# Reordering the head loops of a delta-rule recurrence on TensorE

**Profile.** How to read it: one execution, slowest core, us unless ns; L and a number is a source line. 1 busy time by engine, 2 the same in 40 slices (tenths; PEclk the granted TensorE clock), 3 DMA queues, 4 the chain that set the end, 5 groups by cost and what they waited for, 6 DMA issues and landing times. The chain is left out here.

```text
span 3357.7 us, 45032 instructions
## 1 busy us (share of the span) xinstructions
PE 2753.9 (82%) x16239; PEld 2330.0 (69%) x16239; DVE 1217.6 (36%) x1745; ACT 530.9 (16%) x958; POOL 551.1 (16%) x475
## 2 busy tenths in 40 slices
PE   4793688876399898777977799996769999999985
PEld 3781677774283343336956699996669999999984
DVE  3228533333426555300281011111235244253343
ACT  2112111110016511100032010000111011010012
POOL 1210100010010000121100022121144233242330
PEclk8896888886699999898987699998979999999997
DMA  3130800010310164575104411112011111111111
GB/s 116 45 134 0 273 4 1 0 18 13 125 47 0 44 177 148 157 239 176 45 14 167 139 39 40 47 30 91 13 38 42 40 44 40 49 44 40 43 36 61
DMA packets 248361, 236.44 MB, mean 70 GB/s; under 512 B 21784, under 2 KB 238593, under 8 KB 246418
## 3 DMA queue, kind: packets, MB, share of 16 engines
q1 hardware_dynamic: 196356, 167.98, 16.2%
q10 hardware_dynamic: 48816, 58.47, 5.3%
q0 software_dynamic: 3072, 8.39, 0.8%
HBM read 211.51 MB, written 45.11 MB: 76 GB/s over the span
## 5 line engine op out<-in xcount | busy, mean ns | idle before, releaser
L129 PE MATMUL ps<-ml,fu_wh 128*128 128x352 f32 (+1 forms) x1056 | 346.1, 328 | 47.0 <-POOL fu_wl L123 47.0
L131 PE MATMUL ps<-mh,fu_wl 128*128 128x352 f32 (+1 forms) x1056 | 345.7, 327 | 0.0
L130 PE MATMUL ps<-mh,fu_wh 128*128 128x352 f32 (+1 forms) x1056 | 345.5, 327 | 0.0
L123 POOL TENSOR_TENSOR fu_wl<-fu_wt,fu_wh 128x1024 fp32r<-128x1024 f32 (+2 forms) x76 | 179.3, 2359 | 378.6 <-DVE fu_wh L118 378.6
L129 PEld LDWEIGHTS ps<-ml,fu_wh 128*128 128x128 f32 x1056 | 199.1, 189 | 47.5 <-POOL fu_wl L123 47.5
L129 PE MATMUL ps<-mx_l,wgh 128*128 128x352 f32 (+1 forms) x576 | 196.4, 341 | 23.8 <-DMA mx_l<-scr_xl 23.8
L130 PEld LDWEIGHTS ps<-mh,fu_wh 128*128 128x128 f32 x1056 | 199.7, 189 | 0.0
L131 PEld LDWEIGHTS ps<-mh,fu_wl 128*128 128x128 f32 x1056 | 198.9, 188 | 0.0
L129 PE MATMUL ps<-al,fu_wh 128*128 128x384 f32 x528 | 176.3, 334 | 26.9 <-POOL al L123 26.9
L131 PE MATMUL ps<-mx_h,wgl 128*128 128x352 f32 (+1 forms) x576 | 189.8, 330 | 0.0
L130 PE MATMUL ps<-mx_h,wgh 128*128 128x352 f32 (+1 forms) x576 | 189.8, 329 | 0.0
(11 more groups left out here) (435 smaller groups left out, 5565.8 us busy)
## 6 DMA issues: line engine op xcount, KB each, us to landing
fu_wt<-in_w_up SPq DMA_DIRECT2D x44, 512.0 KB, 3.8
bs_kp<-in_cache_sb_k SPq DMA_DIRECT2D x144, 128.0 KB, 2.3
out_win_sample<-in_cache_win SPq DMA_DIRECT2D x8, 2040.0 KB, 37.8
bs_kp<-in_cache_sb_k ACTq DMA_DIRECT2D x112, 128.0 KB, 2.4
bs_vp<-in_cache_sb_v SPq DMA_DIRECT2D x96, 128.0 KB, 3.4
bs_vp<-in_cache_sb_v ACTq DMA_DIRECT2D x96, 128.0 KB, 3.1
wgt<-in_w_in SPq DMA_DIRECT2D x24, 512.0 KB, 4.1
fu_wt<-in_w_down SPq DMA_DIRECT2D x24, 384.0 KB, 3.4
```

The lines of the kernel that those rows point to most:

```text
L123: return eng.tensor_tensor(dst.bitcast(F32R), x, xh, ALU.subtract)
L129: nc.tensor.matmul(out, wh, xl, start=start, stop=False)
L130: nc.tensor.matmul(out, wh, xh, start=False, stop=False)
L131: return nc.tensor.matmul(out, wl, xh, start=False, stop=stop)
```

**Timings so far.**

| | before |
|---|---|
| median of 3 runs | 3362.65 us (3359.41 to 3363.13) |
| profiled execution, own time | 3359.41 us |
| its span, first to last instruction | 3357.7 us |
| mean granted TensorE clock | 0.893 |
| PE busy | 2753.9 us (82%), 16239 passes |
| DVE busy | 1217.6 us (36%) |
| ACT busy | 530.9 us (16%) |
| POOL busy | 551.1 us (16%) |
| the delta-rule prompt part | about 350 to 742 us of the span |
| the delta-rule sample part | about 742 to 815 us of the span |

**Reference program.**

```python
A_HEADS = 6
HEAD_DIM = 64
...
    def step(S, inp):
        r_t, w_t, k_t, v_t, kk_t, a_t = inp
        sa = jnp.einsum('bhvk,bhk->bhv', S, -kk_t)
        S = (S * w_t[:, :, None, :] + sa[..., None] * (kk_t * a_t)[:, :, None, :]
             + v_t[..., None] * k_t[:, :, None, :])
        return S, jnp.einsum('bhvk,bhk->bhv', S, r_t)
```

**Patch.**

`HEADS` has `e` outside and `p` inside now, so the three heads of one half come first and then the three of the other. This order holds in `pe_products` and `pe_level` too. In the y, state and output blocks of both parts the loops over heads are joined into one: a head's matmuls into the same PSUM cells stand behind each other, before the next head begins. `start=True` now marks each head's first matmul instead of the first of a bank. The matmuls, their operands and all waits are the same.

```diff
-HEADS = [(e, p, slice(HD * e, HD * e + HD)) for p in range(PAIRS) for e in range(2)]
+HEADS = [(e, p, slice(HD * e, HD * e + HD)) for e in range(2) for p in range(PAIRS)]
...
                 for e, p, rows in HEADS:
-                    nc.tensor.matmul(g.ps[:, e, p * HD:(p + 1) * HD], stg[rows, b, 1, p, :], st[rows, p, :],
-                                     start=(p == 0), stop=False, skip_group_check=True)
-                for e, p, rows in HEADS:
-                    mm = nc.tensor.matmul(g.ps[:, e, p * HD:(p + 1) * HD], ak[:, b, e, p, :],
-                                          tv[:, p, HD * e:HD * e + HD], start=False, stop=True, skip_group_check=True)
+                    out = g.ps[:, e, p * HD:(p + 1) * HD]
+                    nc.tensor.matmul(out, stg[rows, b, 1, p, :], st[rows, p, :], start=True, stop=False)
+                    mm = nc.tensor.matmul(out, ak[:, b, e, p, :], tv[:, p, HD * e:HD * e + HD], start=False, stop=True)
                 mm.then_inc(s["y"], 1)
...
                 for e, p, rows in HEADS:
-                    nc.tensor.matmul(g.ps[rows, 6 + e, p * HD:(p + 1) * HD], g.ident[rows, rows], st[rows, p, :],
-                                     start=(p == 0), stop=False, skip_group_check=True)
-                for e, p, rows in HEADS:
+                    out = g.ps[rows, 6 + e, p * HD:(p + 1) * HD]
                     hc = slice(HD * e, HD * e + HD)
-                    nc.tensor.matmul(g.ps[rows, 6 + e, p * HD:(p + 1) * HD], tk[:, p, hc], tv[:, p, hc],
-                                     start=False, stop=False, skip_group_check=True)
-                for e, p, rows in HEADS:
-                    hc = slice(HD * e, HD * e + HD)
-                    mm = nc.tensor.matmul(g.ps[rows, 6 + e, p * HD:(p + 1) * HD], tb[:, p, hc], um[:, e, p, :],
-                                          start=False, stop=True, skip_group_check=True)
+                    nc.tensor.matmul(out, g.ident[rows, rows], st[rows, p, :], start=True, stop=False)
+                    nc.tensor.matmul(out, tk[:, p, hc], tv[:, p, hc], start=False, stop=False)
+                    mm = nc.tensor.matmul(out, tb[:, p, hc], um[:, e, p, :], start=False, stop=True)
...
-            for p in range(PAIRS):
+            for e, p, rows in HEADS:
+                out = g.ps[0:TS, e, p * HD:(p + 1) * HD]
                 for b in range(NB):
-                    for e in range(2):
-                        rows = slice(HD * e, HD * e + HD)
-                        nc.tensor.matmul(g.ps[0:TS, e, p * HD:(p + 1) * HD], am[rows, p, b, :], s0[rows, p, b, :],
-                                         start=(p == 0 and b == 0), stop=False, skip_group_check=True)
-            for e, p, rows in HEADS:
-                mm = nc.tensor.matmul(g.ps[0:TS, e, p * HD:(p + 1) * HD], ak[:, 0, e, p, :],
-                                      tv[:, p, HD * e:HD * e + HD], start=False, stop=True, skip_group_check=True)
+                    nc.tensor.matmul(out, am[rows, p, b, :], s0[rows, p, b, :], start=(b == 0), stop=False)
+                mm = nc.tensor.matmul(out, ak[:, 0, e, p, :], tv[:, p, HD * e:HD * e + HD], start=False, stop=True)
             mm.then_inc(s["y"], 1)
```

More of the change, by code:

```diff
@@ L867, in sequential @@
                 for e, p, rows in HEADS:
-                    nc.tensor.matmul(g.ps[rows, 4 + e, p * P:(p + 1) * P], st[rows, p, :], stg[rows, b, 0, p, :],
-                                     start=(p == 0), stop=False, skip_group_check=True)
-                for e, p, rows in HEADS:
+                    out = g.ps[rows, 4 + e, p * P:(p + 1) * P]
                     hc = slice(HD * e, HD * e + HD)
[L872 to L876, removed]
+                    nc.tensor.matmul(out, st[rows, p, :], stg[rows, b, 0, p, :], start=True, stop=False)
+                    nc.tensor.matmul(out, tv[:, p, hc], rk[:, b, e, p, :], start=False, stop=False)
+                    mm = nc.tensor.matmul(out, um[:, e, p, :], rb[:, b, e, p, :], start=False, stop=True)
                 mm.then_inc(s["o"], 1)
@@ L1068, in _ @@
             eng.wait_ge(s["ue"], 1)
-            for p in range(PAIRS):
+            for e, p, rows in HEADS:
+                hc = slice(HD * e, HD * e + HD)
                 for b in range(NB):
[L1071 to L1081, removed]
+                    nc.tensor.matmul(g.ps[rows, e, p * TS + NQ * b:p * TS + NQ * b + NQ], s0[rows, p, b, :],
+                                     stg[rows, 0, 0, p, NQ * b:NQ * b + NQ], start=(b == 0), stop=False,
+                                     skip_group_check=True)
+                out = g.ps[rows, e, p * TS:(p + 1) * TS]
+                nc.tensor.matmul(out, tv[:, p, hc], rk[:, 0, e, p, :], start=False, stop=False, skip_group_check=True)
+                mm = nc.tensor.matmul(out, um[:, e, p, :], rb[:, 0, e, p, :], start=False, stop=True,
+                                      skip_group_check=True)
             mm.then_inc(s["o"], 1)
@@ L1084, in _ @@
             for e, p, rows in HEADS:
-                nc.tensor.matmul(g.ps[rows, 2 + 2 * p + e, :], g.ident[rows, rows], s0[rows, p].rearrange("k b v -> k (b v)"),
-                                 start=True, stop=False)
-            for e, p, rows in HEADS:
-                nc.tensor.matmul(g.ps[rows, 2 + 2 * p + e, :], tk[:, p, HD * e:HD * e + HD],
-                                 vx[:, e, p].rearrange("t b v -> t (b v)"), start=False, stop=False)
-            for e, p, rows in HEADS:
-                mm = nc.tensor.matmul(g.ps[rows, 2 + 2 * p + e, :], tb[:, p, HD * e:HD * e + HD],
-                                      ux[:, e, p].rearrange("t b v -> t (b v)"), start=False, stop=True)
+                out = g.ps[rows, 2 + 2 * p + e, :]
+                hc = slice(HD * e, HD * e + HD)
+                nc.tensor.matmul(out, g.ident[rows, rows], s0[rows, p].rearrange("k b v -> k (b v)"), start=True, stop=False)
+                nc.tensor.matmul(out, tk[:, p, hc], vx[:, e, p].rearrange("t b v -> t (b v)"), start=False, stop=False)
+                mm = nc.tensor.matmul(out, tb[:, p, hc], ux[:, e, p].rearrange("t b v -> t (b v)"), start=False, stop=True)
             mm.then_inc(s["o"], 1)
```

**Predicted.** PE, busy 82% of the span, was taken to bound the kernel. Eight prompt units at +12 us (+96) and the sample part's +20 on 3359.41 us gave 3475, or 3479 us for the median; range 3405 to 3520.

**Outcome.** New time over old: 1.0443, so slower.

The changed kernel took 3509.45 us (median of 4 runs, 3504.46 to 3512.13), and the kernel before, run beside it, 3361.03 us (3355.15 to 3363.13). The ratio is 1.0443, with a 95% interval from 1.0428 to 1.0457. The forecast was 3479 us, so the direction and the place were right and the price was 30 us short, inside the range.

A forecast was written before the change was run, and what follows sets the result against it.

The forecast's parts named there:

- What bounds the stage: Prompt recurrence, 427 to 742 us: the chain runs through every PE block, so time added to a block adds to the total.
- The reach of three passes: PE starts a pass of the other half past three waiting passes, not nine; products then grow 0.5 us per unit.
- Strict order: Rival for line 747's products: other-half passes start only behind all earlier ones, about 15 us more, 3494 us; chance 0.07.
- surviving pairs: Rival for the joined blocks: PE reaches past a whole head of K=128 passes, +0 to +5 us, 3365 us; chance 0.03.
- Every change is paid: Joined y, state and output blocks: each switch between K=64 and K=128 costs 0.11 us (high clock) or 0.16 (low).
- Free changes: Rival for the joined blocks: K changes between short runs cost nothing, only pairs are lost, 3430 us; chance 0.13.
- Which clock level holds: Prompt units: mostly the low clock, y half and half, giving +12 us per unit and +96 us for eight.
- all high: Lower bound for a prompt unit, every block at the high clock level: +3.1 us.
- all low: Upper bound for a prompt unit, every block at the low clock level: +15.9 us.
- The sample part: Its y block +6 us, output block +3.5, state block +10; together +8 to +38, taken +20 with rounding.
- The clock rival: Rival for prompt and sample blocks: high clock with free K changes, so not slower, 3360 us; chance 0.03.
- The range: Whole kernel: 3405 to 3520 us, cut from block bounds of 3396 and 3528.

The follow-up runs named there:

- the all-128 kernel: Changed kernel with the prompt part's state stored block by block with zeros, so all its matmuls there contract K=128, loops still joined: 3394.50 us, 1.0104.
- the version joined by pair: Kernel before, prompt loops joined by pairs of heads (both halves of each line in turn), 16 changes of K per unit instead of 4: 3385.48 us, 1.0090.
- The kernel with T and U joined: Kernel before with the new order of heads; lines 859 and 863, and 872 and 875, joined per head in the prompt part: 3391.53 us, 1.0091.

**Why the prediction was right, and what was mis-sized.**

- *What bounds the stage* held. PE goes through its blocks in turn, DVE and ACT do the same work, and what a block gained came out in the time. The rest of the program stayed within 2.8 us.
- *The reach of three passes* held. With the order of heads alone each burst of K=64 passes costs two turns more (0.89 to 1.16 us), and in the all-128 kernel the other half joins beside the last three passes. But it isn't what keeps pairs apart in the joined blocks. With the old order of heads only four passes of K=128 stand between a state term and the next one of the other half, and the state block is as long (6.16 us): no pass joined across a change of K. Strict order (3494 us) and surviving pairs (3365) fell with these runs. By the total alone strict order stood nearer to the 3509 us measured than the forecast did, and it took the kernel with the order alone (3373 us, where strict order wants 3430) to rule it out. With it fell the Trainium skill's strict start order ("TensorE: Matmul & The Clock Gate", Part 3, The mechanism) for these two-pass matmuls. The products grew from 39.9 to 45.8 us in eight units, 0.7 us each, where 0.5 was taken.
- *Every change is paid*: held. Free changes would have given 3430 us for the whole, and 3361 for the version joined by pair, which took 3385. The rule cited from the Trainium skill ("TensorEngine Tiling (Array Packing)", Tiling Modes, Key Properties), that a change of mode drains the engine, fits these traces: a change of K costs 0.14 us at the high level and 0.19 at the low one, after two passes as after twelve, and a change of M 0.19 us at the low level. I had taken 0.11 and 0.16. Over 30 added changes and eight units the 0.03 is 7 us.
- *Which clock level holds*: this is the term that was mis-sized. Between 3.1 us per unit (all high) and 15.9 (all low) I took 12, with y half and half and state and output not fully low. Measured were 122.2 / 8 = 15.3 us per unit. The state and output blocks took 16.2 us in every unit, where the all-low bound was 15.8 (measured +10.0, taken +8). The y block took 5.0 us in the first and 7.5 in the second unit of a duo (+3.9, taken +3.5), and u, products and the rest brought another 1.4, where 0.5 was taken. In the unit shown, the clock fell at 432.6, inside the y block, and stayed down for 58 us, through both units and into the products of the next two.
- *The sample part*: +25.7 where 20 was taken. y grew by 8.5 us (taken 6, bounds 1.8 and 8.3), the output block by 10.1, of which the filled wait hid 2.8, so 7.3 (taken 3.5, bounds 0.5 and 7.7), and the state block by 9.7 (taken 10, since the clock rose in it as before). The u block, for which nothing was taken, grew by 0.6. The same term again: two of the three blocks came out at about their low-level bound.
- *The clock rival*, 3360 us, wanted the opposite of what happened.
- *The range* was cut from 3528 to 3520 us, because its end would need one clock level in every unit. That reason didn't hold: the state and output blocks were at the low level in all eight units, and the result lies 11 us under the end of the range.

Where the 122 us of the prompt part come from can be put together from these runs. Lost pairs at the high level are 6 x 0.112 + 18 x 0.053 + 18 x 0.107 = 3.6 us per unit, 28 for eight. Changes at the high level are 30 x 0.145 x 8 = 35 us, products 6. That is 69 us, and the other 53 are put down to the clock, which was low for 265 us of the part instead of 109. The sum fits the all-128 kernel. That kernel keeps 34 us of it (pairs and products), less 5 for the turns that it wins back and 5 for the four changes per unit that even before had. Its low stretches shrank by 31 us to 78, worth at most 16. That makes +9 or a little more, and it came out at +9.7. What it shows directly is changes and clock together, 112 us; the split between them is an estimate, not measured.

What stays open is what the clock follows. The runs show that the low stretches grow with K alternating and with M alternating, and that the clock is high for most of the same work when neither does (0.92 from 427 to 742 us in the all-128 kernel). Alternation isn't all of it. The kernel with T and U joined has no added change and yet 129 us at the low level, and the kernel before is low in every one of its state blocks.

**What to carry over.**

Before joining loops over matmuls of different tile shapes, count the changes of K or M in the instruction stream and multiply by 0.14 to 0.19 us each. Where small matmuls stand in line, allow for a low clock as well, which here cost more than the changes themselves by the estimate above (53 us against 35). Keep matmuls of one shape together, alternate the partition halves, and where shapes must alternate, pad with zeros to one shape: K=128 with half the rows zero was no slower than a K=64 pass that runs alone. Padding gives up pairs where M is 128, though: line 842's twelve passes of K=64 take 0.89 us, and line 845's twelve of K=128 take 1.55. And move a wait behind the matmuls that don't need it. It paid three times the length of the waits here, with less time at the low clock.

**What the runs showed of the hardware, unexpected.**

- PE counts as busy for 16.12 of 16.20 us while the clock stays at the 1.2 GHz level. The same passes in the same order with K=128 throughout hold 1.00 in that unit. A high busy share in the profile was thus no sign that the clock would rise, and that was the error in the forecast.
- A change of M (64 to 128 columns and back) costs what a change of K costs, 0.19 us at the low level, and lengthens the low stretches as much (78 to 128 us, with K 78 to 117), with K=128 in every pass.
- A pass of one half starts beside the last three passes of the other half, but not across a change of K: four K=128 passes between two K=64 ones kept every pair apart.
- Filling 0.74 us waits, eight of them, gave 20 us, and the low stretches shrank from 109 to 75 us.
